# The index stage and the key picking moved ahead of the features, in a hybrid attention and RWKV-7 block

### What is the reference?

```python
h = layer_norm(concatenate([meta, x]))            # 528 tokens, width 1024
p = h @ w_in                                      # one projection for both head groups
# A: sparse attention
c_q, c_kv, k_idx_raw, w_idx = split(p[:A_COLS])
c_q = rms_norm(c_q);  q = c_q @ w_uq;  q_idx = c_q @ w_iq
k_idx = layer_norm(k_idx_raw)
score = sum_h relu(q_idx[h] @ k_idx.T) * w_idx[h]
sel = top_k(score, 132)                           # of 528 keys, for each query
attention = softmax(q @ k[sel].T * scale - alibi) @ v[sel]
# B: RWKV-7, a recurrence over the tokens, for each of 8 heads
S = S * w_t + (S @ a_t) b_t + v_t k_t;  y_t = S @ r_t
# both
h = layer_norm(ALPHA * h + concatenate([attention, y]) @ w_out)
h = layer_norm(ALPHA * h + conv_ffn(h))           # width 2816, gelu gate
```

### What was edited?

The list of steps gets another order. First come the projection of the index keys, the window's projection and its transposes, then `wa`, `k0`, the index scores of the eight heads, and the rounds of the key picking, three at once, four between the scans of the decays, ten ahead of the projection `k1`. The other projections and the features follow, then all of `ba`. During the inversion now stand the keys, the values, the first pairs and twenty steps of attention. The window's weights get a place and loads of their own at the start. The low part of every unit but the first is made by GpSimd. The blocks' inverses, which went back over DRAM, are turned on VectorE by one transpose, and the matmuls read them in that form. One buffer fewer takes early weights (`RAW_INV` 3 to 2).

```diff
-EARLY_TOP = 6
+EARLY_ATTENTION = 20
 def mixers():
-    steps = projections("k0")
+    steps = projections("ki") + [("pw",), ("pwT",), ("kmean",)] + projections("wa")
+    steps += [("ssq",), ("kvar",), ("widx",)] + projections("k0") + [("sq", 0), ("th",), ("qi",)] + all_of("ix", HEADS)
+    steps += TOP[:3]
     for j in range(NJ):
-        steps += projections(f"k{j + 1}" if j < NJ - 1 else "wa") + [("sq", j)]
-    steps += [("th",)] + projections("ki") + [("ss",)] + all_of("a")
-    for j in range(NJ):
-        steps += [("z", j), ("scan", j)]
-    steps += all_of("pow")
-    steps += [("kn", 0), ("kn", 1), ("ft", 0)] + projections("v0") + [("kn", 2), ("ft", 1), ("kn", 3), ("ft", 2)]
-    steps += [("pw",), ("ft", 3), ("pwT",), ("ba", 0), ("ba", 1)] + projections("v1") + [("rd",), ("ba", 2), ("ba", 3)]
-    steps += projections("kv") + [("ba", 4), ("kmean",), ("ssq",)] + projections("v2")
-    steps += [("kvar",), ("widx",), ("qi",), ("invb",), ("sskv",), ("inv0", 0)] + projections("v3") + [("inv0", 1)]
-    steps += all_of("ix", HEADS) + [("qp",)]
-    inversion = [("inv", n) for n in range(len(INV_PIECES))]
-    first_pairs = stage(0) + stage(1) + solve(0) + turn(0) + stage(2) + [("bo",), ("br",)]
-    steps += merged(merged(first_pairs, all_of("kp") + all_of("vp", 3)), inversion)
+        steps += [("z", j), ("scan", j)] + TOP[3 + j:4 + j]
+    steps += all_of("a") + TOP[3 + NJ:]
+    for j in range(1, NJ):
+        steps += projections(f"k{j}") + [("sq", j)]
+    steps += [("ss",)] + projections("kv") + all_of("pow") + [("kn", 0), ("sskv",), ("kn", 1), ("ft", 0)]
+    steps += projections("v0") + [("kn", 2), ("ft", 1)] + projections("v1") + [("kn", 3), ("ft", 2)]
+    steps += projections("v2") + [("ft", 3)] + projections("v3") + all_of("ba", OUT_PAIR + 1)
+    steps += [("rd",), ("qp",), ("invb",), ("inv0", 0), ("inv0", 1)]
+    inversion = [("inv", n) for n in range(len(INV_PIECES))] + [("invd",)]
+    pairs = all_of("kp") + stage(0) + all_of("vp", 3) + stage(1) + [("bo",), ("br",)] + attention()[:8]
+    pairs += solve(0) + turn(0) + stage(2) + attention()[8:EARLY_ATTENTION]
+    steps += merged(pairs, inversion)
     rwkv = solve(1) + merged(turn(1) + stage(3), solve(2))
     rwkv += merged(turn(2) + stage(4), solve(3)) + merged(turn(3), solve(4)) + turn(4)
-    return steps + TOP[:EARLY_TOP] + merged(rwkv, TOP[EARLY_TOP:] + attention())
+    return steps + merged(rwkv, attention()[EARLY_ATTENTION:])
...
-POOL_UNITS = [0, 2]
+POOL_UNITS = SPLIT[1:]
...
             load_unit(0)
-            load_unit(1)
+            for n, dst in enumerate((w_win1[:, 0:2], w_win1[:, 2:4], w_win1[:, 4:6], w_win2)):
+                at = 0
+                for lo, cols in WINDOW_PARTS:
+                    sp.dma_start(dst[:, :, at:at + cols], win[:, 2 * n:2 * n + 2, lo:lo + cols]).then_inc(s(f"w_win{n}"), 16)
+                    at += cols
+                if n == 1:
+                    load_unit(1)
+            sp.dma_start(wiq, w_iq[0].rearrange("(k p) n -> p k n", p=P)).then_inc(s("w_index"), 16)
...
-            sp.dma_start(blocks_out.rearrange("n s t -> n (s t)"), Xi[0:NBLK, :]).then_inc(s("inverses_out"), 16)
-            sp.wait_ge(s("inverses_out"), 16)
-            for n, pairs in enumerate(SENT):
-                for q in range(4):
-                    sp.dma_start(blocks_at(q, pairs), blocks_of(blocks_out, q, pairs)).then_inc(s(f"inverses{n}"), 16)
-
+            sp.wait_ge(s("inverses"), 1)
...
+            def inverses_by_step():
+                dve.wait_ge(s("inverted_pool"), 1)
+                V.transpose(XD.rearrange("s n t -> s t n"), Xi.rearrange("n (s t) -> n t s", t=BLK)).then_inc(s("inverses"), 1)
```

More of the change, by code:

```diff
@@ L101 @@
 NBLK = 4 * OUT_PAIR * HEADS
-SENT = [(1, 2), (3, 4)]
 POOL_COLUMN = 9
@@ L182, in mixers @@
+    steps += merged(pairs, inversion)
     rwkv = solve(1) + merged(turn(1) + stage(3), solve(2))
     rwkv += merged(turn(2) + stage(4), solve(3)) + merged(turn(3), solve(4)) + turn(4)
-    return steps + TOP[:EARLY_TOP] + merged(rwkv, TOP[EARLY_TOP:] + attention())
+    return steps + merged(rwkv, attention()[EARLY_ATTENTION:])
 MIXERS = mixers()
-NO_SLOT = ("rd", "invb", "sq", "th", "top", "scan", "pow", "ft", "inv0", "inv", "V", "E")
+NO_SLOT = ("rd", "invb", "sq", "th", "top", "scan", "pow", "ft", "inv0", "inv", "invd", "V", "E")
@@ L218 @@
     UNITS += [("p_" + _step[1], _step[1])] if _step[0] == "p" else []
-    UNITS += [("pw", k) for k in range(KT_D)] if _step[0] == "pw" else []
 UNITS += [("mix", k) for k in range(KT_D)]
@@ L230 @@
 RAW, RING = 4, 3
-RAW_PARTS, RAW_INV, RAW_KEYS, RAW_NORM, RAW_PAIRS, RAW_VALUES = 2 * RING, 3, 9, 2, 6, 3
+RAW_PARTS, RAW_INV, RAW_KEYS, RAW_NORM, RAW_PAIRS, RAW_VALUES = 2 * RING, 2, 9, 2, 6, 3
 EARLY_RAW = RAW + RAW_PARTS + RAW_INV
 LATE_RAW = EARLY_RAW + RAW_KEYS + RAW_NORM + RAW_PAIRS + RAW_VALUES
-SPLIT = [u for u, (_job, _) in enumerate(UNITS) if u < FIRST_OUT and _job != "pw"]
-POOL_UNITS = [0, 2]
+SPLIT = list(range(FIRST_OUT))
+POOL_UNITS = SPLIT[1:]
 def due(job):
-    end = FIRST["pw"] if JOBS[job] < JOBS["pw"] else FIRST_OUT
-    last = min(sum(u <= LASTU[job] for u in SPLIT) + RING - 2, len(SPLIT) - 1)
-    return min(SPLIT[last] + 1, end)
+    return min(LASTU[job] + RING, FIRST_OUT)
 def width(u):
     job, _ = UNITS[u]
-    return UP_BLOCKS[int(job[-1])][1] if job[:-1] in ("gate", "val") else WINDOW_COLS if job == "pw" else D
-def parts_in(u):
-    return len(WINDOW_PARTS) if UNITS[u][0] == "pw" else 1
+    return UP_BLOCKS[int(job[-1])][1] if job[:-1] in ("gate", "val") else D
 NSLOT = 4
@@ L365, in layer @@
         assert end["win_shift"] <= end["y_root"]
-        relu, wiq, kiT, qiT = lay(end["Rw"], relu=(2, T), wiq=(2, 512), kiT=(T,), qiT=(NJ, WIN))
+        w_win1, = lay(end["wuv"], w_win1=(6, WINDOW_COLS))
+        w_win2, = lay(end["SC"], w_win2=(2, WINDOW_COLS))
+        assert end["w_win1"] <= SIZE and end["w_win2"] <= end["tw"]
+        w_win = [w_win1[:, k] for k in range(6)] + [w_win2[:, k] for k in range(2)]
+        relu, wiq, kiT, qiT = lay(0, relu=(2, T), wiq=(2, 512), kiT=(T,), qiT=(NJ, WIN))
         Pp, key_sq = lay(end["Rw"], Pp=(NJ, NCH * (CH + 1)), key_sq=(NJ, TP))
-        assert end["qiT"] <= end["vtok"] and end["key_sq"] <= end["vtok"]
+        assert end["qiT"] <= end["BT"] and end["key_sq"] <= end["vtok"]
         key_norm = Aa[:, NJ - 1, :]
-        N, Ni, Xi, N0, X0 = lay(
-            end["wuv"], N=(len(PAIRS), HEADS, CH), Ni=(BLK * BLK,), Xi=(BLK * BLK,), N0=(META * META,), X0=(META * META,))
-        Ti, Tp = ptmp[:, 0:256], ptmp[:, 256:512]
+        N, Xi, N0, X0 = lay(
+            end["wuv"], N=(len(PAIRS), HEADS, CH), Xi=(BLK * BLK,), N0=(META * META,), X0=(META * META,))
+        Ni, Ti, Tp = lay(end["N"] + 2 * D, Ni=(BLK * BLK,), Ti=(256,), Tp=(256,))
+        assert end["X0"] <= end["N"] + 2 * D
+        XD = Ni.rearrange("p (n t) -> p n t", t=BLK)
         TOK, = lay(base, TOK=(NBUF, NJ, 4, P))
@@ L447, in raw_arrival @@
             if u < FIRST_OUT:
-                return s(f"raw{u % RAW}"), sum(map(parts_in, range(u % RAW, u + 1, RAW)))
+                return s(f"raw{u % RAW}"), u // RAW + 1
             n = u - FIRST_OUT
@@ L533, in load_unit @@
                 before = u - (RAW if u < FIRST_OUT else LATE_RAW)
[L534 to L540, removed]
-                dst, rows = raw_weights(u), slice(P * k, P * (k + 1)) if job[:2] != "p_" else None
[L542 to L547, removed]
+                if 0 <= before < FIRST_OUT - RAW:
+                    sp.wait_ge(s("high"), split(before))
+                    low_part_made(sp, before)
+                elif before >= FIRST_OUT:
+                    unit_used(sp, before)
+                dst, rows = raw_weights(u), slice(P * k, P * (k + 1)) if job[:2] != "p_" else None
                 if job[:2] == "p_":
@@ L594, in _ @@
             sp.dma_start(meta_in.rearrange("i s t -> s i t"), N[own, 0, :, own]).then_inc(s("meta_sent"), 16)
+            for pair in range(1, OUT_PAIR + 1):
+                evacuated(sp, f"ba_{pair}")
+            for q in range(4):
+                cols = slice(BLK * (q % 2), BLK * (q % 2 + 1))
+                src = N[BLK * q:BLK * (q + 1), 1:OUT_PAIR + 1, :, cols].rearrange("s p i t -> s (p i) t")
+                dst = blocks_in[BLK * q:BLK * (q + 1)].rearrange("n s t -> s n t")
+                sp.dma_start(dst, src).then_inc(s("blocks_sent"), 16)
             sp.wait_ge(s("meta_sent"), 16)
             sp.dma_start(N0[0:HEADS, :], meta_in.rearrange("i s t -> i (s t)")).then_inc(s("meta_here"), 16)
[L598 to L607, removed]
-                for q in range(4):
-                    sp.dma_start(blocks_of(blocks_in, q, pairs), blocks_at(q, pairs)).then_inc(s("blocks_sent"), 16)
-            sp.wait_ge(s("blocks_sent"), 64 * len(SENT))
+            sp.wait_ge(s("blocks_sent"), 64)
             sp.dma_start(Ni[0:NBLK, :], blocks_in.rearrange("n s t -> n (s t)")).then_inc(s("blocks_here"), 16)
@@ L624, in _ @@
```

(49 more changed lines are left out.)

16 lines of the change are left out of this document (removed).

### What did one profiled run look like?

The page is one execution under the profiler, slowest core; times in us unless marked ns, Lnnn a source line. Parts: engine busy times, 40 slices in busy tenths (PEclk is TensorE's granted clock), DMA queues, the critical chain, the costliest instruction groups (busy, mean ns, idle before and its releaser), DMA issues.

```text
span 406.1 us, 7020 instructions; the slowest of 8 cores (397.4 to 406.1 us)
## 1 busy us (share of the span) xinstructions
PE 335.4 (83%) x2880; PEld 230.8 (57%) x2880; DVE 210.3 (52%) x361; ACT 126.5 (31%) x224; POOL 80.2 (20%) x134
## 2 busy tenths in 40 slices
PE   0139999989599989971697998999958999999981
PEld 0139999763299948641575787899313333445320
DVE  2889221599853595989898654321431020033105
ACT  1564445890343335441115453222100020101010
POOL 5678112014300488800000000000010000000001
PEclk9999999998989996995555998555995999999997
DMA  7952932004903104914400008500899999999000
GB/s 204 223 140 56 233 92 66 2 0 133 277 34 54 53 13 140 317 65 115 172 2 0 3 2 280 190 2 5 213 303 322 350 310 334 329 351 371 12 0 26
DMA packets 40147, 58.82 MB, mean 145 GB/s; under 512 B 13198, under 2 KB 26659, under 8 KB 40117
## 3 DMA queue, kind: packets, MB, share of 16 engines
q1 hardware_dynamic: 39605, 56.68, 46.2%
q10 hardware_dynamic: 368, 1.18, 0.9%
q0 software_dynamic: 144, 0.52, 0.4%
HBM read 56.92 MB, written 1.33 MB: 143 GB/s over the span
## 4 chain that ended last, share of the span: by engine, by line
PE 41%; issue 27%; DVE 17%; ACT 5%; DMA 5%; POOL 4%; POOLq 0%; SPq 0%; DVEq 0%; ACTq 0%
PE slot L1510 33%; PE slot L1589 4%; DVE SC L1231 3%; DVE m L1228 2%; DMA w_raw<-w_in 2%; DMA xin<-x_rows 2%; DVE Xi L1324 2%; PE slot L1709 2%; DVE ptmp L1322 2%; POOL h_tok L710 2%; POOL mv L699 2%; PE slot L1623 2%; DVE TOK L1352 1%; DVE kiT L1198 1%; DVE tKv L1208 1%
## 5 line engine op out<-in xcount | busy, mean ns | idle before, releaser
L699 POOL TENSOR_TENSOR mv<-mv,mhalf 128x1 f32<-128x1 f32 (+2 forms) x7 | 9.6, 1376 | 231.8 <-DVE mv L1110 231.8
L1510 PE MATMUL slot<-hT_hi,w_hi 128*128 128x264 f32 x176 | 52.7, 299 | 0.0
L1510 PE MATMUL slot<-hT_hi,w_lo 128*128 128x264 f32 x176 | 51.7, 294 | 0.0
L1510 PE MATMUL slot<-hT_lo,w_hi 128*128 128x264 f32 x176 | 51.7, 294 | 0.0
L1510 PEld LDWEIGHTS slot<-hT_hi,w_hi 128*128 128x128 f32 x176 | 35.0, 199 | 0.8 <-ACT csig L872 0.4
L1510 PEld LDWEIGHTS slot<-hT_lo,w_hi 128*128 128x128 f32 x176 | 35.0, 199 | 0.0
L1510 PEld LDWEIGHTS slot<-hT_hi,w_lo 128*128 128x128 f32 x176 | 34.9, 198 | 0.0
L1510 PE MATMUL slot<-TOK,N 32*32 32x64 f32 x352 | 21.5, 270 | 14.0 <-issue 9.8
L1543 PE MATMUL slot<-ident,h_tok 128*128 128x128 f32 (+1 forms) x32 | 7.2, 406 | 25.6 <-POOL h_tok L710 25.6
L1510 PEld LDWEIGHTS slot<-TOK,N 32*32 32x32 f32 x352 | 17.7, 141 | 15.3 <-issue 14.8
L1475 DVE TENSOR_TENSOR tap_terms<-slot,parT 128x512 f32<-128x512 f32 (+1 forms) x6 | 3.6, 641 | 37.7 <-PE slot L1905 37.7
(11 more groups left out here) (309 smaller groups left out, 768.6 us busy)
## 6 DMA issues: line engine op xcount, KB each, us to landing
w_raw<-w_in SPq DMA_DIRECT2D x11, 512.0 KB, 5.5
raw_keys<-w_ffn_up SPq DMA_DIRECT2D x9, 512.0 KB, 8.9
raw_keys<-w_ffn_up SPq DMA_DIRECT2D x9, 384.0 KB, 11.9
raw_pairs<-w_ffn_up SPq DMA_DIRECT2D x6, 512.0 KB, 10.3
raw_pairs<-w_ffn_down SPq DMA_DIRECT2D x6, 512.0 KB, 13.9
raw_parts<-w_ffn_down SPq DMA_DIRECT2D x6, 512.0 KB, 16.0
raw_parts<-w_ffn_up SPq DMA_DIRECT2D x5, 512.0 KB, 19.4
w_raw<-w_in SPq DMA_DIRECT2D x8, 256.0 KB, 3.0
```

What stands on the lines that cost most here:

```text
L699: pool.tensor_tensor(mv[0:r, k, 3:4], mv[0:r, k, 2:3], mhalf[0:r, :], ALU.pow).then_inc(s("rstd"), 1)
L1510: last = pe.matmul(dst, a, b, start=n == 0, stop=n == len(pairs) - 1)
```

### How long did it take before?

| | us |
|---|---|
| median of 3 runs | 407.32 (407.31 to 407.5) |
| span of the profiled execution, slowest core | 406.1 (cores 397.4 to 406.1) |
| PE busy | 335.4 (83%) |
| DVE busy | 210.3 (52%) |
| ACT busy | 126.5 (31%) |
| POOL busy | 80.2 (20%) |

### What did the forecast say?

The prediction took TensorE to set the time between the projections and the mixers' end, and transfers the feed-forward tail. Its terms, 15 + 6 - 3 - 3 - 1 = 14 us faster, gave 393 us, range 380 to 409.

### Did it help?

Run time went up by 8.1%.

The changed kernel took 446.83 us (median of 4 runs, 440.54 to 457.21), the kernel before 407.41 us in the same measurement: a ratio of 1.081 (95% interval 1.072 to 1.091). The slower executions, left out of the ratio, differ from the others by cores that were granted a lower TensorE clock. The profiled execution took 440.54 us, with a span of 438.8 us on its slowest core and 428.8 us on its fastest; before it was 406.1 and 397.4 us.

The account below looks back on a forecast made before the run.

Parts of the forecast that it names:

- some 15 us of idle time should go: From 180 to 220 us, where VectorE picks keys: of TensorE's 18.2 us of idle time some 15 should go.
- 6 us of half clock: From 180 to 220 us: TensorE's 21.8 us of work at half clock should cost about 6 us less.
- the stretch from 40 to 60 us: Where the picking rounds were to go: TensorE busy all 20 us, VectorE only 5.8 us.
- 3 to 4 us of new gaps around the index heads and the decays: A cost of 3 to 4 us, where VectorE, ScalarE and four PSUM slots pace TensorE; 3 in the sum.
- 3 us at the start: At the kernel's start: a cost of some 3 us, as the parameters queue behind the window's weights.
- GpSimd's low parts: Low parts moved from VectorE to GpSimd: 2.87 us each, well under the length of a projection.
- The feed-forward tail: The part held by transfers: it should move forward whole with the mixers' end.
- the one buffer fewer: In the feed-forward tail: a loss of about 1 us.
- The forecast of a slower end: After the projections: index chain, block exchange and inversion unhidden, TensorE waiting some 25 us, about 416 us; slower had chance 0.24.

### Why was the prediction wrong?

**The main cause.** The kernel became 8.1% slower because the new order leaves TensorE idle or at half clock ahead of the inversion, on which the recurrence waits, and because the projections start late. ("Slow time" below is what the lower clock costs: busy time times one less the granted clock; "work" is busy time less slow time.) Up to the output projection the slowest core lost 31.9 us: 7.8 us by the later start, 20.3 us by more slow time and 7.9 us by more idle time, less 4.1 us of work. From the start of the projections to the inversion TensorE spent 38.7 us idle or slowed where it had spent 9.9 us. Behind the inversion only 0.6 us of idle and slow time was saved in sum, and the work moved from there to ahead of it (19.0 us less behind, 14.9 us more ahead) bought little.

Two repairs show it, by the stages. The first loads the parameters first and no longer lets ScalarE wait for the third weight unit ahead of the last split of the tokens. The second spreads three projections among the index heads and moves the values' roots behind the first feature and ten rounds of picking behind the features. The last three rows are from one chip and one measurement, with the kernel before beside them for the ratio; its own row is from its first profile. The borders are medians of the eight cores:

| us | inversion begins | output projection begins | fastest core | ratio of the whole |
|---|---|---|---|---|
| before | 143.3 | 280.6 | 397.4 | 1 |
| changed kernel | 198.3 | 315.9 | 429.6 | 1.102 |
| start repaired | 191.3 | 305.3 | 421.9 | 1.070 |
| start and order repaired | 176.1 | 295.0 | 409.6 | 1.075 |

By the slowest core's time, the last column, the repaired order gained nothing: in each of its executions two to four cores took 424.8 us or more, in the profiled one two, because of a granted clock of 0.79 to 0.80 in the feed-forward part, where the other six had 0.93. So the causes are shown up to the output projection, and as a gain in the whole time only the start's is: the fastest core took 421.9 to 423.4 us in three of that kernel's four executions, against 429.6 to 431.1 us for the changed kernel beside it. The changed kernel itself gave ratios of 1.081 and 1.102 in two measurements, so that not all of the difference between 1.102 and 1.070 is the start's.

**The stretch from 180 to 220 us: some 15 us of idle time should go, and 6 us of half clock.** The forecast put all 18.2 us in which TensorE was idle there down to the picking of keys on VectorE. Over half of it was something else. These are TensorE's wait in the kernel before and the transfers beside it, on the queue that SyncE issues:

```profile
179.31 0.67 PE L1510 MATMUL slot<-Rw,KT 64*64 64x2 f32 x32
189.75 1.92 PE L1510 MATMUL slot<-TOK,N 32*32 32x64 f32 x32 [9.76 <-issue]
```

```profile
182.66 0.33 SPq L628 DMA_DIRECT2D blocks_out<-Xi  x1
185.31 4.03 SPq L632 DMA_DIRECT2D N<-blocks_out  x8
```

For 9.8 us TensorE waited for the blocks' inverses, which VectorE finished at 182.6 us and which then went to DRAM and back. Behind sums that VectorE made between or after rounds of picking it waited 5.4 us (2.4 and 3.0). The change took the way over DRAM out as well, by one transpose on VectorE, and the wait at that place is now 1.8 us:

```profile
236.79 1.92 PE L1484 MATMUL slot<-TOK,Ni 32*32 32x64 f32 x32 [1.76 <-issue]
```

No run takes this step alone. Against the kernel before, idle time from the inversion on fell by 3.8 us only, as new waits came, the longest of 6.0 us for VectorE's part of the attention. The moves of the picking and the attention do gain: with both put back behind the inversion and all else as changed, TensorE idled 10.7 us more there and the ratio was 1.112 where the changed kernel had 1.081 and 1.102. The forecast's 15 us is not far from this 10.7, but as it was worked out from a wait that was mostly another's, that is in part luck. The half clock did not go: from the inverses to the output projection the granted clock was 0.64 before and 0.61 after, 29.1 us of slow time in both. What stands there is narrow matmuls of the recurrence and the attention, and with less of them they run at half clock as before.

**The rounds go to the stretch from 40 to 60 us, where VectorE was busy 5.8 us.** They did not. The rounds need the index scores first, and in the changed kernel they ran from 100.6 to 132.7 us, the last ten in a row. Here are the first and the last of the seventeen:

```profile
100.60 0.71 DVE L1202 MAX8 m<-SC 66x8 f32<-66x528 f32 x1
130.96 0.71 DVE L1202 MAX8 m<-SC 66x8 f32<-66x528 f32 x1
```

**"3 to 4 us of new gaps around the index heads and the decays."** This is the step that failed most: the term was 3 us in the sum, and from the heads to the first feature it was 9.3 us of idle and 15.2 us of slow time. The prediction looked for gaps and took the clock as given. TensorE waited 4.5 us for the index keys, and the clock fell; then for 24 us it was busy all the time, nearly all of it with matmuls over 64 partitions, and the clock stayed at 0.50 until the full projections came back:

```profile
85.32 12.69 PE L1484 MATMUL slot<-kiT,qiT 64*66 64x512 f32 x29 [4.49 <-DVE kiT L1178]
```

Here are the stretches of the kernel after: busy us (instructions) of PE, PEld, DVE, ACT, POOL, then granted clock, DMA share, GB/s.

```profile
64.00:82.00 18.00, 16.82 (x132) 15.37 (x130) 9.01 (x15) 7.89 (x13) 7.48 (x4) 1.00 0.14 34
82.00:88.00 6.00, 2.68 (x5) 0.98 (x6) 3.07 (x5) 3.55 (x5) 0.14 (x1) 0.77 0.37 101
88.00:94.00 6.00, 6.00 (x18) 2.18 (x17) 2.29 (x3) 1.66 (x4) 0.00 (x0) 0.50 0.00 0
...
106.00:112.00 6.00, 6.00 (x19) 4.63 (x18) 5.86 (x9) 3.75 (x8) 0.32 (x1) 0.50 0.01 3
112.00:118.00 6.00, 6.00 (x50) 6.00 (x48) 5.83 (x11) 0.81 (x2) 2.41 (x1) 0.95 0.32 87
```

With full projections put among the heads they ran at clock 1.00, so it is what stands around them in the order that decides. That edit took the wait of 4.5 us away too, so no run tells the wait's part from the neighbours'. The Trainium skill ("TensorE: Matmul & The Clock Gate", section "HAM oscillation — how this bites in real kernels") tells how a wait between groups of matmuls lets the array fall back to half rate, so that the next group starts cold. The wait of 4.5 us ahead of the heads agrees; that the clock stayed down while TensorE was busy is the trace's own word.

**What mending the clock alone brought.** Nothing in the time: with the full projections among the heads and no other edit the kernel took a ratio of 1.079, as one wait of 16.7 us for VectorE's reciprocal of the key norms, behind ten rounds of picking, came in its place. The prediction put the rounds where VectorE was idle without asking what stood behind them in VectorE's own list. VectorE was coupled to TensorE at a second place as well: it idled 13.2 us for the values' roots ahead of the features.

```profile
152.14 3.45 DVE L1182 RECIPROCAL tKv<-tKv 128x528 f32<-128x528 f32 x1 [13.24 <-ACT tKv L794]
```

With the values' roots moved behind the first feature, and nothing else, the inversion began 5.0 us earlier by the median and the fastest core took 423.5 to 425.0 us, not 428.8 to 431.1 (ratio 1.062).

**"3 us at the start."** It was 7.8 us, and not by the parameters, as the prediction had it: with their loads put first the projections began no earlier, at 45.4 us. ScalarE's list makes the high part of the third weight unit ahead of the last split of the tokens, and that unit's transfer queues behind 3.7 MB of window weights (worked out from their shape, 1024 rows by 896 columns of 4 bytes). With that high part made later as well, the projections began at a median of 36.4 us, not 43.3, and the inversion 7.0 us earlier.

**GpSimd's low parts.** The price was right or better, 2.54 us each in the mean against 2.87 us. Their side effect was not in the sum: the four features took 26.8 us on VectorE and not 22.9 us. The timelines of VectorE and GpSimd after show one such meeting: VectorE's operation alone and then beside GpSimd's low part, and that low part:

```profile
157.03 0.52 DVE L1224 TENSOR_SCALAR BT<-aT,parT 128x576 f32<-128x576 f32 x1
...
162.53 1.92 DVE L1224 TENSOR_SCALAR BT<-aT,parT 128x576 f32<-128x576 f32 x1
```

```profile
161.23 2.89 POOL L483 TENSOR_TENSOR w_lo<-w_raw,w_hi 128x1024 fp32r<-128x1024 f32 x1
```

The Trainium skill ("SBUF — State Buffer", section "Who interferes with whom") has VectorE and GpSimd share a pair of ports: a VectorE instruction in a mode that uses it, which this kind of operation can enter, and one of GpSimd exclude each other, and the one that came first holds it for its whole instruction. The end of the slow operation at 164.4 us, just after GpSimd's at 164.1 us, agrees with it.

**The feed-forward tail.** It moved as one piece, as forecast: 122.0 and 122.7 us from the output projection to the end. The 1 us given for the one buffer fewer was 0.7 us at most.

**The forecast of a slower end.** It named the right side and the wrong place. It had the exchange of the blocks leave TensorE waiting after the projections, for 416 us in all. From the first feature to the inversion TensorE idled 3.6 us, as keys, values and the last projections filled it. VectorE did wait 7.8 us for the exchange ahead of the inversion, so that part of this forecast is borne out. Most of the loss lay earlier, ahead of the first feature, in the stages that the change put first.

**What stays open.** With both repairs the output projection still begins 14.4 us later than before by the median (295.0 us against 280.6) and 11 us later on the slowest core (295.2 us against 284.1): 3.3 us from the start, 6.4 us of slow time, 2.7 us of idle time, less 1.6 us of work. The fastest core of the kernel before was anywhere from 384.5 to 398.4 us in the executions beside these kernels, so its 397.4 us is no firm mark. An order that has the key picking early and none of this was not tried.

### What carries over to other kernels?

Before idle time is put down to the engine that is busy beside it, read which wait ends it: here 9.8 of 18.2 us ended with blocks that came back over DRAM. When steps are moved to where an engine is idle, read three things: whether their inputs are ready there, which clock TensorE had beside those steps and what wide work keeps it there, and what stands behind the moved steps in the list of the engine that takes them. A stage taken off the end gained idle time here and no clock, as what stayed there ran at half clock anyhow. And a large load put first delays every load behind it, also those that an engine needs ahead of its first real work only because its list says so.

### What did the runs show of the hardware that was not expected?

- A TensorE that is busy without a gap can be at half clock (1.2 of 2.4 GHz) all the while: 6.00 of 6 us busy at 0.50 in four slices in a row, nearly all of it with matmuls over 64 partitions. The same matmuls with full projections between them had 1.00.
- Cores of one execution fall into groups by the clock granted in the recurrence: in the changed kernel the output projection began at 306 to 309 us on four cores and at 312 to 316 us on the other four, by the same program; from 240 to 306 us the first four were granted 0.73 and the others 0.63 to 0.66. In the feed-forward part two cores of a profiled execution (6 and 7 of the changed kernel in its second measurement, 4 and 5 of the kernel with both repairs) had 0.79 to 0.80 where others had 0.93, and took 139 to 141 us for it where those took 122 to 123.
- A VectorE operation of 0.52 us took 1.92 us beside a GpSimd operation.
